# An encoder layer on one core: expert results scaled when copied, and gathered by adding DMAs onto x1

## The chip, the cores and the metric

The kernel runs on one core of a Trainium2 chip. The metric is device time in microseconds of one execution; it has three timed runs, and one further execution was profiled. Engines are called PE (TensorE), VectorE (DVE in the profile), ScalarE (ACT), POOL (GpSimd) and SP (SyncE).

## The reference, cut to what matters

One layer of a streaming encoder over 576 tokens (512 of a prompt, 64 of a sample) with a model width of 1024. A mixer (gated linear recurrence plus sparse attention) is followed by a layer norm, giving x1; then a hierarchical mixture of experts and a second layer norm:

```
g_w, e_w                       # per token: 1 of 4 groups, 2 of its 4 experts, weights of choice
combine = one_hot(group) * (g_w * e_w)
for each of 16 experts:        # D = 1024, F = 256
    h = silu(x1 @ w_gate) * (x1 @ w_up)
    y += (h * combine) @ w_down
out = layer_norm(alpha * x1 + y, ln2_g, ln2_b)      # alpha = 2 ** 0.25
```

All is float32. Each token has results of exactly two experts.

## The kernel before, in words

Everything lies in one function, `encoder_layer`, with one hand-written instruction stream per engine; semaphores order them, and nothing is planned by a scheduler. Tokens stand in five tiles (`NT`), four of 128 rows and one of 64 (`ROWS`). The mixer takes the first 560 us or so and is not touched.

**Routing.** VectorE finds each token's two experts (masks M1, M2) and its rank among the tokens of an expert. From one-hot ranks (`hot`) and PE products it gets `stok`, the list of up to `CAP` = 112 tokens of each expert. `weights_first` (from line 2128) begins the softmaxes and works out `dest` (lines 2136 to 2141), the row of each choice's result in `ys_d`; `weights_last` ends with the two weights of choice of each token in `cols[:, 8]` and `cols[:, 9]`. If an expert has more than 112 tokens, `flag` is set and every engine enters a slow extra stage under `If(over > 0)`; it isn't entered with these inputs.

**Expert loop**, e = 0 to 15. POOL gathers an expert's rows of x1 (line 1658). PE turns them (line 1165), multiplies with gate and up weights (1179), turns the hidden values (1188) and multiplies with the down weights (1202). Float32 precision comes from splitting each operand in a high part (ScalarE: ghi 1546, dhi 1562, xTh 1569, hTh 1583) and a low part (VectorE: glo 2165, dlo 2226, xTl 2231, hTl 2243), with three matmuls in place of one. PE's order within e is gate_up(e), tokens of e + 1, down(e - 1), turn(e). `result_copy` on ScalarE (line 1590) brings the result of e from PSUM to `ysb`, two buffers, and `store_y` (1595) writes it to `ys_d` in DRAM from ScalarE's queue. SP loads 3 MB of weights for each expert (lines 676 to 680) into four slots, each load behind a wait for the products that free its slot.

**Tail.** After expert 15's gate and up products SP reloads x1 into `xr` (line 716); VectorE scales it by alpha (2266) and builds diagonal tiles `dg` of the weights of choice (2286). PE adds xr for tiles 1 to 4 into PSUM by identity matmuls (`residual`, 1235). POOL's `gather_results` waits for all sixteen stores and then issues ten indirect gathers, tile by tile with both choices (1691), of 128 rows of 4 KB (64 for the last tile), into `yg`. PE multiplies each by its diagonal tile and adds (`results`, 1244); tile 0 is summed on VectorE (2304). For each tile VectorE takes the moments (2036 to 2039), an inverse root (2045 to 2047) and shift (2292); ScalarE normalises (1640); gain and bias go to POOL for tiles 0 and 1 (1704, 1708), to VectorE and POOL for tiles 2 and 3 (2296, 1708), and VectorE does all of tile 4 (2313, 2315). SP stores each tile as it is done (749).

```
            def gather_results(rows):
                for j in range(2):
                    pool.wait_ge(m_ys[j], 16 * NX // 2)
                pool.wait_ge(s_dest, 1)
                for i in range(NT):
                    r = ROWS[i]
                    for c in range(2):
                        pool.indirect_dma_start(yg[0:r, i, c, :], None, rows,
                                                bass.IndirectOffsetOnAxis(ap=dest[0:r, c, i:i + 1], axis=0)).then_inc(s_yg[i], 16)
```

Of the kernel before, what the change touches and what calls it, by code (L numbers as in the profile page):

```python
# [6 lines left out]
F32 = mybir.dt.float32  # L7
# [7 lines left out]
P = 128  # L15
# [41 lines left out]
CHUNKS = {"kt": 1, "br": 4}  # L57

# [86 lines left out]
POOL_GAINS = 2  # L145
DVE_NORMS = 1
# [13 lines left out]
def encoder_layer(nc, x_prompt, x_sample, cache_k, cache_v, cache_idx_k, state_hgrn, w_in, hg_norm_w,  # L160
# [21 lines left out]
    ys_d = nc.dram_tensor("ys_d", [NX * SLOT, D], F32).ap()  # L182

    with ExitStack() as ctx:
# [178 lines left out]
        dg = Area(ra.at - 5120)("dg", [P, 2, NT, P])  # L363
# [16 lines left out]
        yg = Area(0)("yg", [P, NT, 2, D])  # L380
# [20 lines left out]

        pp = ctx.enter_context(nc.psum_tensor("pp", [P, 4, 512], F32))
# [12 lines left out]
        total = lambda i: (xr[:, 0, :], pwf[0], pwf[1], ppf[0], ppf[1])[i]  # L415
# [118 lines left out]
        ys_v = ys_d.rearrange("(b s e) d -> e b s d", e=NX, b=BLOCKS)  # L534
# [39 lines left out]
        def _(sp):  # L574
# [126 lines left out]
            sp.wait_ge(s_x1d, 16 * NT)  # L701
# [13 lines left out]
            sp.wait_ge(m_gu, NX)  # L715
            sp.dma_start(xr[:, 0:4, :], x1_d[0:TP].rearrange("(i p) d -> p i d", p=P)).then_inc(s_xr, 16)
            sp.wait_ge(s_flag, 1)
            over = sp.value_load(flag[0:1, 0:1], min_val=0, max_val=1)
            with sp.If(over > 0):
# [6 lines left out]
                sp.wait_ge(m_ys[0], 16 * NX // 2)  # L726
                sp.wait_ge(m_ys[1], 16 * NX // 2)
                with sp.Fori(0, NX) as e:
                    for k in range(1, BLOCKS):
# [8 lines left out]
                        sp.dma_start(ys_v[e, k], ysb[0:CAP, 0, :]).then_inc(e_ys, 16)  # L738
# [4 lines left out]
            for i in range(NT):  # L743
                if i < NT - DVE_NORMS:
                    sp.wait_ge(s_out, i + 1)
                else:
                    sp.wait_ge(s_last, i + 1 - (NT - DVE_NORMS))
                dst = y_prompt[0, i * P:(i + 1) * P] if i < 4 else y_sample[0]
                sp.dma_start(dst, xr[0:ROWS[i], i, :]).then_inc(s_store, 16)
# [8 lines left out]
        def _(pe):  # L758
# [446 lines left out]

            expert_tokens(0)
            spin(6)
            for e in range(NX):
# [5 lines left out]
                expert_turn(e)  # L1214
            expert_down(NX - 1)
            over = pe.value_load(flag[0:1, 0:1], min_val=0, max_val=1)
            with pe.If(over > 0):
                pe.wait_ge(m_yc, NX)
# [10 lines left out]
                pe.wait_ge(m_yc, NX + NX * (BLOCKS - 1))  # L1229


            def residual(i):
                r = ROWS[i]
                for half in range(2):
                    pe.matmul(total(i)[0:r, half * 512:(half + 1) * 512], ident[0:r, 0:r], xr[0:r, i, half * 512:(half + 1) * 512],
                              start=True, stop=False)

            def results(i):
                r = ROWS[i]
                pe.wait_ge(s_dg, NT + 2 * i)  # L1240
                pe.wait_ge(s_yg[i], 32)
                for c in range(2):
                    for half in range(2):
                        mm = pe.matmul(total(i)[0:r, half * 512:(half + 1) * 512], dg[0:r, c, i, 0:r],
                                       yg[0:r, i, c, half * 512:(half + 1) * 512], start=False, stop=(c == 1))
                mm.then_inc(s_tx, 1)

            pe.wait_ge(s_dg, NT)
            pe.wait_ge(m_yc, NX)
            for i in range(1, NT):  # L1250
                residual(i)
            for i in range(1, NT):
                results(i)
# [3 lines left out]
        def _(act):  # L1257
# [264 lines left out]
            def deviation(i, ready, done):  # L1522
                act.wait_ge(ready, i + 1)
                r = ROWS[i] if done is s_sd2 else P
                act.activation(rstd[0:r, i:i + 1], mv[0:r, i, 1:2], ACT.Sqrt, bias=small[0:r, 1:2]).then_inc(done, 1)
# [59 lines left out]
            def result_copy(e):  # L1585
# [4 lines left out]
                act.activation(ysb[0:CAP, e % 2, :], ppf[1][0:CAP], ACT.Copy).then_inc(m_yc, 1)  # L1590

            def store_y(e):

                act.wait_ge(m_yc, e + 1)
                act.dma_start(ys_v[e, 0], ysb[0:CAP, e % 2, :]).then_inc(m_ys[e % 2], 16)
# [23 lines left out]
            for e in (NX - 2, NX - 1):  # L1619
                result_copy(e)  # L1620
                store_y(e)
# [747 lines left out]
```

## Time and profile before

| | |
|---|---|
| median of three runs | 794.53 us (793.48 to 795.81) |
| the profiled execution | 792.67 us |
| its span, first to last instruction | 790.8 us |
| PE busy | 737.5 us, 93% of the span |
| VectorE busy | 556.2 us, 70% |
| ScalarE busy | 391.9 us, 50% |
| POOL busy | 41.0 us, 5% |
| DMA | 131.97 MB, mean 167 GB/s |

Busy time of PE overlaps from one matmul to the next, so a busy PE is not a PE at its peak. A row of the timeline gives start, duration, engine, line, operation, output and inputs, shapes and count; in brackets stands how long the engine was idle before, and what ended that. A row of the chain gives start, duration and what was on the path; "issue" is time in which the engine waited for nothing that the profile shows. PEclk is the granted clock of PE as a share of 2.4 GHz.

### The profile page before, as it was taken

The page shows a single profiled execution, that of the slowest core. Times are in us where ns is not written, and L with a number is a line of the kernel's source. Part 1 is how long each engine was busy: PE and PEld are TensorE (multiplying, and loading weights), DVE is VectorE, ACT ScalarE, POOL GpSimd, SP SyncE. Part 2 cuts the span into 40 slices and gives each one's busy share as a digit, 9 for nine tenths or more (in the row PEclk, how much of TensorE's full clock was granted, in tenths as well). Part 3 has the DMA queues.
Part 4 walks back from the last instruction along what each step waited for, and adds up shares of the span by engine and source line. Part 5 has one row for each costly group of instructions (what it writes and reads, how often), then busy time and mean ns, then how long its engine had stood idle before and what let it go on. Part 6 is the DMA issues. An engine that isn't in the chain of part 4 may idle for free.

```text
span 790.8 us, 13410 instructions
## 1 busy us (share of the span) xinstructions
PE 737.5 (93%) x5289; PEld 640.9 (81%) x5289; DVE 556.2 (70%) x1027; ACT 391.9 (50%) x651; POOL 41.0 (5%) x39
## 2 busy tenths in 40 slices
PE   6999999999999899989999999999878999998974
PEld 5989999999999899977778989987666777776631
DVE  4144968788884999777754465574886999978656
ACT  4347762467525432255556532310326888878512
POOL 0000000000000000000000000000010000010056
PEclk8999999999999999999999999999979999999988
DMA  7332131121223324145020693560649999999673
GB/s 236 115 114 62 56 98 55 55 88 51 85 85 110 107 95 127 54 159 167 16 70 31 219 354 115 149 239 27 241 152 310 352 371 363 383 366 383 226 255 134
DMA packets 95408, 131.97 MB, mean 167 GB/s; under 512 B 10672, under 2 KB 77232, under 8 KB 95344
## 3 DMA queue, kind: packets, MB, share of 16 engines
q1 hardware_dynamic: 87632, 106.98, 40.8%
q0 software_dynamic: 3360, 12.06, 4.9%
q10 hardware_dynamic: 4352, 12.06, 3.9%
q8 instruction: 43, 0.70, 0.4%
q14 instruction: 21, 0.17, 0.1%
HBM read 111.13 MB, written 19.81 MB: 166 GB/s over the span
## 4 chain that ended last, share of the span: by engine, by line
PE 70%; DVE 13%; ACT 6%; DMA 5%; issue 5%; POOL 1%; SPq 0%; ACTq 0%; DVEq 0%; POOLq 0%
PE pp L828 27%; PE pw L1179 12%; PE pp L1026 5%; PE pp L1202 5%; PE pp L808 3%; PE pw L886 2%; ACT w_hi L1270 2%; DVE w_lo L1722 2%; PE pw L995 2%; PE pw L975 2%; PE pp L959 2%; PE pp L1165 1%; DMA xtok<-in_x_prompt_dram 1%; DMA yg<-ys_d,dest 1%; PE pp L784 1%
## 5 line engine op out<-in xcount | busy, mean ns | idle before, releaser
L828 PE MATMUL pp<-x_hi,w_hi 128*128 128x288 f32 (+1 forms) x608 | 188.0, 309 | 4.6 <-DVE w_lo L1722 3.2
L828 PE MATMUL pp<-x_lo,w_hi 128*128 128x288 f32 (+1 forms) x608 | 179.6, 295 | 0.0
L828 PE MATMUL pp<-x_hi,w_lo 128*128 128x288 f32 (+1 forms) x608 | 179.5, 295 | 0.0
L828 PEld LDWEIGHTS pp<-x_hi,w_hi 128*128 128x128 f32 (+1 forms) x608 | 115.0, 189 | 12.8 <-issue 9.8
L828 PEld LDWEIGHTS pp<-x_lo,w_hi 128*128 128x128 f32 (+1 forms) x608 | 113.9, 187 | 0.2
L828 PEld LDWEIGHTS pp<-x_hi,w_lo 128*128 128x128 f32 (+1 forms) x608 | 113.7, 187 | 0.0
L1722 DVE TENSOR_TENSOR w_lo<-w_raw,w_hi 128x2048 fp32r<-128x2048 f32 (+1 forms) x30 | 67.1, 2235 | 32.5 <-ACT w_hi L1270 32.2
L2165 DVE TENSOR_TENSOR glo<-wgu,ghi 128x1024 fp32r<-128x1024 f32 x64 | 76.7, 1219 | 7.7 <-ACT ghi L1546 7.7
L1546 ACT ACTIVATE ghi<-wgu 128x1024 fp32r<-128x1024 f32 x64 | 65.6, 1054 | 7.8 <-DMA wgu<-in_w_up_dram 7.8
L1179 PE MATMUL pw<-ghi,xTh 128*112 128x512 f32 x128 | 52.0, 406 | 8.0 <-issue 8.0
L1270 ACT ACTIVATE w_hi<-w_raw 128x2048 fp32r<-128x2048 f32 (+1 forms) x30 | 55.9, 1865 | 4.9 <-ACT gring L1306 4.1
L1658 POOL DMA_INDIRECT xg<-x_d,stok x16 | 16.7, 1045 | 696.2 <-DVE stok L2215 579.4
L1179 PE MATMUL pw<-glo,xTh 128*112 128x512 f32 x128 | 51.1, 399 | 0.0
L1179 PE MATMUL pw<-ghi,xTl 128*112 128x512 f32 x128 | 50.9, 398 | 0.0
L808 PE MATMUL pp<-w_hi,x_hi 128*128 128x256 f32 (+1 forms) x160 | 45.2, 282 | 0.0
L808 PE MATMUL pp<-w_hi,x_lo 128*128 128x256 f32 (+1 forms) x160 | 45.1, 282 | 0.0
L808 PE MATMUL pp<-w_lo,x_hi 128*128 128x256 f32 (+1 forms) x160 | 45.1, 282 | 0.0
L2226 DVE TENSOR_TENSOR dlo<-wd,dhi 128x1024 fp32r<-128x1024 f32 x30 | 35.4, 1221 | 10.9 <-ACT dhi L1562 10.9
L828 PE MATMUL pp<-y_hi,w_hi 128*128 128x288 f32 x128 | 38.0, 297 | 2.0 <-DVE gring L2005 2.0
L828 PE MATMUL pp<-y_hi,w_lo 128*128 128x288 f32 x128 | 37.7, 295 | 0.0
L1179 PEld LDWEIGHTS pw<-ghi,xTh 128*112 128x112 f32 x128 | 22.6, 177 | 17.2 <-issue 10.1
L1844 DVE TENSOR_REDUCE AT<-Gm 64x64 f32<-64x448 f32 x36 | 34.4, 957 | 0.9
(341 smaller groups left out, 1606.9 us busy)
## 6 DMA issues: line engine op xcount, KB each, us to landing
w_raw<-in_w_in_dram SPq DMA_DIRECT2D x23, 1024.0 KB, 5.3
wgu<-in_w_gate_dram SPq DMA_DIRECT2D x16, 1024.0 KB, 13.3
wgu<-in_w_up_dram SPq DMA_DIRECT2D x16, 1024.0 KB, 16.1
wd<-in_w_down_dram SPq DMA_DIRECT2D x16, 1024.0 KB, 14.7
ys_d<-ysb ACTq DMA_DIRECT2D x16, 448.0 KB, 6.9
gates_d<-gring ACTq DMA_DIRECT2D x16, 288.0 KB, 2.1
w_raw<-in_w_out_dram SPq DMA_DIRECT2D x4, 1024.0 KB, 6.9
gates_early<-gates_d SPq DMA_DIRECT2D x4, 576.0 KB, 4.1
```

What stands on the lines that cost most here:

```text
L808: mm = pe.matmul(pp[0:r, b, 0:GW], lx[:, k, part * P:part * P + r], rw[:, g % 2, k, :], start=(k == 0 and y == 0), stop=(k == last and y = ...
L828: mm = pe.matmul(pp[0:wide, b, 0:HT], lw, rx, start=(k == 0 and y == 0), stop=(k == last and y == 2))
L1026: mm = pe.matmul(pp[0:r, 2 * b + j // 2, GW * (j % 2):GW * (j % 2 + wide)], lx[:, k, i * P:i * P + r], w, start=(k == 0 and y == 0), stop= ...
L1179: mm = pe.matmul(pw[0:CAP, e % 2, :], lx[:, k, :], rw[:, k, :], start=(k == 0 and y == 0), stop=(k == KD - 1 and y == 2))
L1202: mm = pe.matmul(ppf[1][0:CAP, half * 512:(half + 1) * 512], lh[:, f, :], rw[:, half * 512:(half + 1) * 512], start=(f == 0 and y == 0), s ...
L1270: act.activation(w_hi(g)[:, :, 0:width], raw[:, g % RAW, :, 0:width], ACT.Copy).then_inc(s_wh, 1)
L1546: act.activation(ghi[e % 2][:, 2 * n:2 * n + 2, :], wgu[e % WS][:, 2 * n:2 * n + 2, :], ACT.Copy).then_inc(m_gh, 1)
L1658: pool.indirect_dma_start(xg[0:CAP, j, :], None, x1_d, bass.IndirectOffsetOnAxis(ap=stok[0:CAP, e:e + 1], axis=0)).then_inc(m_g[j], 16)
L1722: dve.tensor_tensor(w_lo(g)[:, :, 0:width], raw[:, g % RAW, :, 0:width], w_hi(g)[:, :, 0:width].bitcast(F32), ALU.subtract).then_inc(s_wl, 1)
L1844: ins = dve.tensor_reduce(AT[lo:lo + HALF, u % 2, lo:lo + HALF], Gm[lo:lo + HALF].rearrange("p l t -> p t l"), AX.X, ALU.add)
L2165: dve.tensor_tensor(glo[e % WS][:, 2 * n:2 * n + 2, :], wgu[e % WS][:, 2 * n:2 * n + 2, :], ghi[e % 2][:, 2 * n:2 * n + 2, :].bitcast(F32) ...
L2226: dve.tensor_tensor(dlo[e % WS][:, f, :], wd[e % WS][:, f, :], dhi(e)[f][:].bitcast(F32), ALU.subtract).then_inc(m_dl, 1)
```

## The change

`wsl` is a table, slot by expert, of weights of choice divided by alpha. PE makes it after expert 0 from `hot` (`slot_weights`, ten small matmuls). `result_copy` scales by it, with Identity in place of Copy. The layer norm is then taken of x1 + y / alpha, with its epsilon divided by alpha squared, so that x1 is not scaled.

Results of experts 0 to 13 (`EARLY`) go to `ye_d`, whose last row (`NONE`) is zero and is written at the start. x1 is loaded into `Gt` (`xo(i)`) after expert 13's gate and up products. POOL, once expert 13's store and x1 have landed, issues ten indirect gathers that add onto `xo(i)`: all first choices, then all second choices, each of these after the first of its tile has landed. Choices of experts 14 and 15 point at the zero row.

Results of experts 14 and 15 (`LATE`) stay on the chip, split in `yhi` and `ylo`. VectorE makes one-hot matrices `sel` of their tokens during experts 2 to 6 (`late_slots`), and PE adds `sel` times the results to each tile (`late`). For tiles 1 to 4 PE also adds `xo(i)` by identity matmuls (`gathered`); for tile 0 VectorE adds it.

The finding of destinations moves from `weights_first` to behind `tokens_low(0)`. `dg`, the alpha scaling, `residual`, `results` and the gathers into `yg` go. The extra stage for full experts is adapted and left out here.

```
+LATE = 2
+EARLY = NX - LATE
+NONE = EARLY * CAP
...
SP
+            sp.wait_ge(s_ones, 3)
+            sp.dma_start(ye_d[NONE:NONE + 1].rearrange("a (p f) -> (a p) f", p=HALF), AT[HALF:P, 0, 0:D // HALF]).then_inc(s_x1d, 16)
...
             expert_down(NX - 1)
-            sp.wait_ge(m_gu, NX)
-            sp.dma_start(xr[:, 0:4, :], x1_d[0:TP].rearrange("(i p) d -> p i d", p=P)).then_inc(s_xr, 16)
+            sp.wait_ge(m_gu, EARLY)
+            sp.dma_start(Gt[:], x1_d[0:TP].rearrange("(i p) d -> p i d", p=P)).then_inc(s_xr, 16)
...
PE
+            def slot_weights():
+                pe.wait_ge(s_wt.sem, s_wt.at(1))
+                for i in range(NT):
+                    for c in range(2):
+                        mm = pe.matmul(pw[:, 3, 288:288 + 2 * NX], hot[:, c, i, :], whl[:, c, i, :],
+                                       start=(i == 0 and c == 0), stop=(i == NT - 1 and c == 1))
+                mm.then_inc(s_wp.sem, 1)
...
                 expert_turn(e)
+                if e == 0:
+                    slot_weights()
...
+            def gathered(i):
+                r = ROWS[i]
+                pe.wait_ge(s_yg[i], 32)
+                for half in range(2):
+                    pe.matmul(total(i)[0:r, half * 512:(half + 1) * 512], ident[0:r, 0:r], xo(i)[0:r, half * 512:(half + 1) * 512],
+                              start=True, stop=False)
+            def late(i, j):
+                r = ROWS[i]
                 for half in range(2):
+                    at, end = half * 512, (half + 1) * 512
+                    if i == 0:
+                        pe.wait_ge(s_ylo.sem, s_ylo.at(1 if j == 0 else 2 + half))
+                    for part, y in enumerate((yhi, ylo)):
+                        mm = pe.matmul(total(i)[0:r, at:end], sel[0:CAP, j, i * P:i * P + r], y[0:CAP, j, at:end],
+                                       start=(i == 0 and j == 0 and part == 0), stop=(j == LATE - 1 and part == 1))
+                if j == LATE - 1:
+                    mm.then_inc(s_tx, 1)
+            pe.wait_ge(s_sel.sem, s_sel.at(1))
+            late(0, 0)
+            gathered(1)
+            late(1, 0)
+            late(0, 1)
+            late(1, 1)
+            for i in range(2, NT):
+                if i == NT - 1:
+                    pe.wait_ge(s_t0.sem, s_t0.at(1))
+                gathered(i)
+                for j in range(LATE):
+                    late(i, j)
...
ScalarE
-                act.activation(ysb[0:CAP, e % 2, :], ppf[1][0:CAP], ACT.Copy).then_inc(m_yc, 1)
+                if e == 0:
+                    act.wait_ge(s_wsl.sem, s_wsl.at(1))
+                act.activation(ysb[0:CAP, e % 2, :], ppf[1][0:CAP], ACT.Identity, scale=wsl[0:CAP, e:e + 1]).then_inc(m_yc, 1)
+            def late_high():
+                act.wait_ge(m_yc, NX - 1)
+                act.activation(yhi[0:CAP, 0, :], ysb[0:CAP, 0, :], ACT.Copy).then_inc(s_yhp.sem, 1)
+                act.wait_ge(m_y, NX)
+                for half in range(2):
+                    at, end = half * 512, (half + 1) * 512
+                    ins = act.activation(yhi[0:CAP, 1, at:end], ppf[1][0:CAP, at:end], ACT.Identity, scale=wsl[0:CAP, NX - 1:NX])
+                    ins.then_inc(m_yc if half else s_yhp.sem, 1)
...
-            for e in (NX - 2, NX - 1):
-                result_copy(e)
-                store_y(e)
+            result_copy(NX - 2)
+            late_high()
...
POOL
+            for j in range(2):
+                pool.wait_ge(m_ys[j], 16 * EARLY // 2)
+            pool.wait_ge(s_dest, 1)
+            pool.wait_ge(s_xr, 112)
+            for c in range(2):
+                for i in range(NT):
+                    r = ROWS[i]
+                    if c == 1:
+                        pool.wait_ge(s_yg[i], 16)
+                    pool.indirect_dma_start(xo(i)[0:r], None, ye_d, bass.IndirectOffsetOnAxis(ap=deste[0:r, c, i:i + 1], axis=0),
+                                            compute_op=ALU.add).then_inc(s_yg[i], 16)
...
VectorE
+            def late_slots(i):
+                r = ROWS[i]
+                if i == 0:
+                    link(dve.tensor_copy(stf[:], stok[:, EARLY:NX]))
+                link(dve.tensor_scalar(shift[:, i, :], stf[:], float(-P * i), None, ALU.add))
+                for j in range(LATE):
+                    ins = dve.tensor_scalar(sel[0:CAP, j, i * P:i * P + r], iota[0:CAP, 0:r], shift[0:CAP, i, j:j + 1], None, ALU.is_equal)
+                if i == NT - 1:
+                    ins.then_inc(s_sel.sem, 1)
...
             tokens_low(0)
+            choice_weights()
+            destinations()
             for e in range(NX):
                 if e >= 1:
                     hidden_low(e - 1)
                     for f in range(2):
                         down_low(e - 1, f)
+                if e == 1:
+                    slot_weights()
+                if 2 <= e < 2 + NT:
+                    late_slots(e - 2)
...
             hidden_low(NX - 1)
-            dve.wait_ge(s_xr, 112)
-            for i in range(NT):
-                r = ROWS[i]
-                dve.tensor_scalar(xr[0:r, i, :], xr[0:r, i, :], ALPHA, None, ALU.mult).then_inc(s_dg, 1)
+            late_low()
...
             for i in range(NT):
                 r = ROWS[i]
+                dve.wait_ge(s_tx, 2 * NT + i + 1)
                 if i == 0:
-                    dve.wait_ge(s_dg, NT)
                     dve.wait_ge(s_yg[0], 32)
-                    for c in range(2):
-                        link(dve.scalar_tensor_tensor(xr[:, 0, :], yg[:, 0, c, :], cols[:, 8 + c, 0:1], xr[:, 0, :], ALU.mult, ALU.add))
-                else:
-                    dve.wait_ge(s_tx, 2 * NT + i)
-                moments(i, total(i), r, s_v2)
+                    dve.tensor_tensor(xo(0), total(0), xo(0), ALU.add).then_inc(s_t0.sem, 1)
+                    dve.wait_ge(s_t0.sem, s_t0.at(1))
+                moments(i, total(i) if i else xo(0), r, s_v2, 1e-5 / ALPHA ** 2)
```

## Rows read from the trace of the kernel before

**Rows 1.** The page's first line.

```profile
span 790.8 us, 13410 instructions
```

**Rows 2.** The chain that ended last, from expert 15's result to the end: start, us, what.

```profile
750.87 1.03 ACT ysb L1590
...
751.93 3.08 DMA ys_d<-ysb
...
755.80 0.95 POOL yg L1691
...
764.67 8.47 DMA yg<-ys_d,dest
...
785.93 1.54 DVE xr L2315
```

**Rows 3.** The timeline of the tail: PE's first identity matmuls, VectorE's tiles.

```profile
754.69 6.29 PE L1235 MATMUL pw<-xr,ident 128*128 128x512 f32 x8 [3.85 <-DVE xr L2266]
...
762.27 2.60 DVE L2304 SCALAR_TENSOR_TENSOR xr<-yg,cols,xr 128x1024 f32<-128x1024 f32 x2 [6.02 <-DMA yg<-ys_d,dest]
...
764.91 1.42 DVE L2036 BATCH_NORM_STATS2 stats<-xr 128x6 f32<-128x512 f32 x2
...
767.76 0.21 DVE L2292 TENSOR_SCALAR nmr<-mv,rstd 128x1 f32<-128x1 f32 x1
...
776.98 1.43 DVE L2036 BATCH_NORM_STATS2 stats<-pp 128x6 f32<-128x512 f32 x2 [0.97 <-PE pp L1244]
...
780.90 1.41 DVE L2036 BATCH_NORM_STATS2 stats<-pp 64x6 f32<-64x512 f32 x2
```

**Rows 4.** Windows of 2 us: length, busy PE PEld DVE ACT POOL, PEclk, DMA share, GB/s.

```profile
736.00:738.00 2.00, 2.00 (x11) 1.42 (x10) 2.00 (x3) 1.32 (x4) 0.00 (x0) 1.00 0.07 27
...
748.00:750.00 2.00, 2.00 (x10) 1.48 (x10) 0.00 (x0) 0.00 (x0) 0.00 (x0) 1.00 1.07 410
...
756.00:758.00 2.00, 2.00 (x3) 0.71 (x3) 0.25 (x2) 0.00 (x0) 1.70 (x2) 0.50 0.32 35
...
760.00:762.00 2.00, 2.00 (x6) 0.91 (x5) 0.00 (x0) 0.00 (x0) 1.44 (x2) 1.00 0.97 340
```

**Rows 5.** The chain in the expert stretch: expert 1, a middle one, the last ones' waits.

```profile
598.66 7.35 PE pw L1179 x24
...
666.88 5.78 PE pw L1179 x24
...
704.95 0.80 issue
...
715.37 1.77 issue
...
726.64 1.44 issue
```

**Rows 6.** The timeline of the routing's end and the expert stretch, several engines.

```profile
575.12 1.27 DVE L2124 TENSOR_SCALAR hot<-iota,rk 128x128 fp32r<-128x128 f32 x6
...
576.44 1.45 PE L1072 MATMUL pw<-Mt,hot 128*128 128x16 f32 x6 [1.24 <-DVE hot L2124]
...
586.25 0.92 ACT L1569 ACTIVATE xTh<-pp 128x896 fp32r<-128x896 f32 x1 [4.54 <-PE pp L1165]
...
587.96 1.09 DVE L2231 TENSOR_TENSOR xTl<-pp,xTh 128x896 fp32r<-128x896 f32 x1
...
598.66 0.46 PE L1179 MATMUL pw<-ghi,xTh 128*112 128x512 f32 x1 [2.38 <-issue]
...
665.69 1.08 DVE L2231 TENSOR_TENSOR xTl<-pp,xTh 128x896 fp32r<-128x896 f32 x1
...
718.73 7.80 SPq L680 DMA_DIRECT2D wd<-in_w_down_dram  x2
...
738.96 0.32 ACTq L1595 DMA_DIRECT2D ys_d<-ysb  x1
```

**Rows 7.** Line 1640's Identity from PSUM: duration ns min/median/max, first and last start, forms.

```profile
L1640 ACT ACTIVATE xr<-pw,nmr,rstd x2: 1204/1204/1205, 772.6 to 776.0; 128x1024 f32<-128x1024 f32 x2
```

More of the change, by code:

```diff
@@ L1229, in _ @@
                 pe.wait_ge(m_yc, NX + NX * (BLOCKS - 1))
-            def residual(i):
+                pe.wait_ge(s_dg, 2 * NT + 3)
+            def gathered(i):
[5 more added lines that the diff above has]
+            def late(i, j):
                 r = ROWS[i]
                 for half in range(2):
-                    pe.matmul(total(i)[0:r, half * 512:(half + 1) * 512], ident[0:r, 0:r], xr[0:r, i, half * 512:(half + 1) * 512],
-                              start=True, stop=False)
-            def results(i):
-                r = ROWS[i]
-                pe.wait_ge(s_dg, NT + 2 * i)
-                pe.wait_ge(s_yg[i], 32)
-                for c in range(2):
[L1243 to L1253, printed above, removed]
+                    at, end = half * 512, (half + 1) * 512
[18 more added lines that the diff above has]
+                    late(i, j)
         @block.scalar
@@ L1524, in deviation @@
                 r = ROWS[i] if done is s_sd2 else P
-                act.activation(rstd[0:r, i:i + 1], mv[0:r, i, 1:2], ACT.Sqrt, bias=small[0:r, 1:2]).then_inc(done, 1)
+                eps = 2 if done is s_sd2 else 1
+                act.activation(rstd[0:r, i:i + 1], mv[0:r, i, 1:2], ACT.Sqrt, bias=small[0:r, eps:eps + 1]).then_inc(done, 1)
             def x1_copy(i):
@@ L1639, in _ @@
                     act.wait_ge(s_nmr, i + 1)
-                    act.activation(xr[:, i, :], total(i), ACT.Identity, scale=rstd[:, i:i + 1], bias=nmr[:, i:i + 1]).then_inc(s_z, 1)
+                    act.activation(xo(i), total(i) if i else xo(0), ACT.Identity, scale=rstd[:, i:i + 1], bias=nmr[:, i:i + 1]).then_inc(s_z, 1)
         @block.gpsimd
@@ new lines, in destinations, with choice_weights @@
+                link(dve.scalar_tensor_tensor(keep[:], early[:], float(-NONE), keep[:], ALU.add, ALU.mult))
+                dve.tensor_scalar(deste[:], keep[:], float(NONE), None, ALU.add).then_inc(s_dest, 1)
+            def choice_weights():
+                for c, m_ in enumerate((M1, M2)):
+                    ins = dve.tensor_tensor(wt[:, c], m_[:].rearrange("p i g e -> p i (g e)"),
+                                            cols[:, 8 + c, :].unsqueeze(2).broadcast_to([P, NT, NX]), ALU.mult)
+                link(ins)
+                flat = lambda t: t.rearrange("p c i e -> p (c i) e")
+                link(dve.tensor_scalar(flat(whl[:, :, :, 0:NX]), flat(wt[:]), 1.0 / ALPHA, None, ALU.mult))
+                dve.scalar_tensor_tensor(flat(whl[:, :, :, NX:2 * NX]), flat(wt[:]), 1.0 / ALPHA, flat(whl[:, :, :, 0:NX]).bitcast(F32),
+                                         ALU.mult, ALU.subtract).then_inc(s_wt.sem, 1)
@@ new lines, in slot_weights @@
+            def slot_weights():
+                dve.wait_ge(s_wp.sem, s_wp.at(1))
+                link(dve.tensor_copy(wlo[:], pw[:, 3, 288 + NX:288 + 2 * NX]))
+                dve.tensor_tensor(wsl[:], wlo[:], pw[:, 3, 288:288 + NX], ALU.add).then_inc(s_wsl.sem, 1)
+            def late_slots(i):
[7 more added lines that the diff above has]
+                    ins.then_inc(s_sel.sem, 1)
@@ new lines, in late_low @@
+            def late_low():
+                dve.wait_ge(s_yhp.sem, s_yhp.at(1))
+                dve.tensor_tensor(ylo[0:CAP, 0, :], ysb[0:CAP, 0, :], yhi[0:CAP, 0, :].bitcast(F32), ALU.subtract).then_inc(s_ylo.sem, 1)
+                for half in range(2):
+                    at, end = half * 512, (half + 1) * 512
+                    dve.wait_ge(m_yc if half else s_yhp.sem, NX if half else s_yhp.at(2))
+                    dve.scalar_tensor_tensor(ylo[0:CAP, 1, at:end], ppf[1][0:CAP, at:end], wsl[0:CAP, NX - 1:NX],
+                                             yhi[0:CAP, 1, at:end].bitcast(F32), ALU.mult, ALU.subtract).then_inc(s_ylo.sem, 1)
@@ L2332, in constants @@
     small[:, 1] = 1e-5
+    small[:, 2] = 1e-5 / ALPHA ** 2
     lower = (t[:, None] < t[None, :]).astype(np.float32)
```

109 lines of the change are left out of this document (71 added, 38 removed).

## The prediction

> **What bounds the kernel now.** I took the span from the page, 790.8 us [rows 1]. The change touches the end of the routing, the expert loop and what follows it, so I read the chain that ended last from its end backwards, then its expert stretch, then the timelines and windows that set the prices.
>
> The last stretch [rows 2] has four links in series. The copy of expert 15's result starts at 750.87; its store lands at 755.01 (751.93 + 3.08); POOL starts the first of ten gathers at 755.80, which is 0.79 after the landing; the gather that completes tile 3 lands at 773.14 (764.67 + 8.47). From there PE and VectorE work to 787.47 (785.93 + 1.54), and the last output lands 3.3 later, at the end of the span. VectorE does not wait for all the gathers: it starts on tile 0 at 762.27, just after that tile's two have landed [rows 3], and works through five tiles until 787.47 with some 3 us of waits between them.
>
> What paces the gathers is the transfer and not the issue. The eighth was issued at 764.67, so POOL issues one each 1.27 us ((764.67 - 755.80) / 7) [rows 2]. But between 762.25 and 773.14 the six gathers of tiles 1 to 3 landed: 1.82 us each. Meanwhile the DMA engines were busy 0.97 of the time, at 340 GB/s [rows 4]. So the first pair's 6.45 us (755.80 to 762.25) is 2.8 of start and landing plus twice 1.82.
>
> In the expert stretch there is hardly any slack beside PE: xTl of the next expert ends at 666.77 (665.69 + 1.08), PE's next gate and up products start at 666.88 [rows 5, 6]. That xTl stands behind the result copy on ScalarE and the weight splits on VectorE. Only the last experts have slack, where PE waited 0.80, 1.77 and 1.44 us for weights, 4.0 in all.
>
> **The change, part by part.**
>
> Before the experts. Finding the destinations moves from ahead of the weights of choice to behind tokens_low(0). xTl of expert 0 started at 587.96, while its input xTh was done at 587.17 (586.25 + 0.92) [rows 6]: about 0.8 us comes off. What VectorE does instead behind it (choice_weights and destinations, some twenty operations of 0.2 us, 4 us) fits into the time in which it waits for expert 0's silu: nothing, and at worst 1 us if that wait is shorter. The early store of the zero row goes through SP's queue while SP waits for its third weight group; it is a few kilobytes: nothing.
>
> In expert 0, PE gets ten small matmuls (slot_weights). Six such took 1.45 us, so ten take 2.4, and PE had been idle for 2.38 just there, ahead of expert 1 [rows 6]: nothing, with the token split of expert 1 as cover. The clock is an extra. The 24 gate and up products take 5.78 us, but took 7.35 in expert 1 [rows 5], behind that idle time; a PE kept busy may not lose the 1.6, and I put half of it, 0.8, to its credit.
>
> In the loop, fourteen result copies become Identity with a scale: 1.20 us by the nearest row [rows 7] against 1.03 [rows 2], 14 × 0.17 = 2.4. The late_slots and slot_weights operations on VectorE come between the weight splits: one comparison over 128 columns takes 0.21 (1.27 for six) [rows 6], ten of them 2.1, and with eight small ones of 0.2, 3.7 in all. As xTl is late next and PE waits for it, these 6.1 us are on the path; the cover is the 4.0 of waits for weights, and the 0.8 and 0.8 above. Sum: +0.6, between -1.5 (the loop hides the small operations) and +2.2 (the clock gives nothing and the waits only cover part).
>
> The gathers' start. Stores of experts 14 and 15 fall away; the gathers now wait for expert 13's, issued at 738.96, and for x1. The x1 load moves from behind expert 15's gate and up products to right behind the last weights: SP's queue is through with those at 726.53 (718.73 + 7.80), the weights have landed by 736 (the DMA share is then 0.07), and 2.1 MB at the 410 GB/s of this same load in its old place take 5.1 us [rows 4, 6]. It stands behind all weights in SP's queue, so it delays none, but it shares the engines with expert 13's store. Both are done at about 742.3, the store's landing comes at about 743.6, and 0.79 later, at 744.4, POOL starts; with the 0.6 it is 745.0. That is 10.8 us earlier than 755.80. So by the trace the gathers begin only while expert 15 is being finished.
>
> The adding gathers. No row shows one. Their number, ten, is as before, and each issue counts. The second choice's gather of a tile waits for the first to land; behind that wait on POOL stand only the other gathers, and when a tile's first lands at least two more are queued on the DMA engines, so the engines don't run dry and the wait costs nothing (at worst one landing, 2.8). An adding gather moves the same rows, so it cannot be under 1.82; it also has to read the 0.52 MB it adds onto. If that reading is free, it is 1.82. If it goes through the engines at the x1 load's 410 GB/s it is 1.28 more, 3.1. If it costs as much as the gather, 3.64. I take 3.1: the x1 load is the row that moves just these bytes. The first tile that PE asks for is tile 1, the seventh issue (four full gathers, a half one, then two): 2.8 + 6.5 × 3.1 = 23.0 us behind the start, at 768.0.
>
> From there to the end. PE's order puts gathered(1) and late(1, 0) ahead of late(0, 1), so even tile 0 stands behind tile 1's gathers. PE has then been idle for over 10 us; after 3.85 us of idle time ahead of 754.69 [rows 3] it ran at a granted clock of 0.50 (1.2 GHz), and at 1.00 (2.4 GHz) from 760 [rows 4]. Gathered(1) is four passes of fp32, 0.8 each by that row (6.29 for eight, the last of them already faster), so 3.4 us at the low clock; late(1, 0) is four matmuls of 0.24 at full clock (5.78 for 24) [rows 5], 1.9 at half, and late(0, 1) another 1.0: tile 0 is ready 6.4 behind tile 1's landing. VectorE then needs 1.3 for the addition (half of 2.60), 3.1 for each of tiles 0, 1 and 2 (764.91 to 767.97), 3.9 for tile 3 (776.98 to 780.90) and 6.5 for tile 4 (to 787.47) [rows 2, 3]: 21.0. At full clock PE needs some 3.6 us for a tile (four passes at half of 0.86, eight matmuls of 0.24), about VectorE's pace, so VectorE, 4 us behind from tile 0 on, hardly waits. With 3.3 for the last store: 6.4 + 21.0 + 3.3 = 30.7.
>
> What goes beside this costs nothing either way: the alpha scaling and the diagonal tiles on VectorE lay under the gathers, and the splits of the last results (late_high, late_low) end by about 754 under the new ones.
>
> **Sum.** 768.0 + 30.7 = 798.7, against 790.8: +7.9 us. The profiled execution took 792.67, 1.9 over its span; the median of the three runs is 794.53, and I carry the difference over to it: 802.4.
>
> **Rivals.** The addition is free (not slower). Then 745.0 + 2.8 + 6.5 × 1.82 + 30.7 = 790.3, -0.5 us, 794.0. It decides from 1.89 us for a gather, where the sum meets 790.8. For it: half of what an engine moves is a write, and reads may go beside; against: a DMA share of 0.97 leaves no room for more bytes.
>
> The addition doubles the transfer: 3.64 each, 802.2, +11.4, 805.9. For it: every row is read twice, and the engines were full. The Trainium skill (Collectives: The Full Stack, section on the bandwidth ceiling) says that an add in the DMA path halves the rate because both operands go through the same read side. By that rule the sum is this rival's; no row here shows an adding transfer.
>
> The issue sets the pace, at 1.27 us: tile 1's second gather is issued 7.6 behind the start and lands 4.1 later (2.8 + 1.27), so the sum is 787.4, -3.4, 791.1. Against it: the plain gathers already were slower than that. A PE that stays at 2.4 GHz would add to this by 2.7 us; the long idle time speaks against it.
>
> **How the numbers follow.** A measurement of this kernel tells about 0.3%, 2.4 us, from no change. I give the forecast 0.42, the doubling 0.18, the free addition 0.28 (of which 0.08 goes below the bound, by the lower end of the expert term), and the pace of the issue 0.12. Faster 0.20, same 0.20, slower 0.60. The range goes from 791 (issue) to 808 (a gather of 4.0); the forecast alone would be 798 to 805 (gathers of 2.4 to 3.5).
>
> **What would show it.** Right: the first adding gather starts near 745, PE's first late product of tile 1 near 768, consecutive landings 3 us apart, VectorE without work from 754 until PE has made tile 0. Wrong: landings 1.8 apart; the gathers starting far from 745; PE at full clock when tile 1 lands; or an expert loop whose end moves by more than 2 us.

## The result, and the profile after

The changed kernel is slower: 799.03 us, median of twenty runs, against 795.59 of the kernel before in the same session. The ratio is 1.0054, 95% interval 1.0040 to 1.0068, so 0.54% or 4.3 us. One of the changed kernel's twenty runs, 832.0 us at a granted clock of 0.832, does not count in the ratio. The profiled execution took 799.34 us with a span of 797.5, 6.7 more than the span of [rows 1]; that pair shows more than the ratio because the profiled execution of before (792.67) lay below its own kernel's median.

The difference has two halves. From the first gather's issue to the end of the span, before needed 35.0 us (755.80 to 790.8) and after needs 54.1 (743.41 to 797.5), 19.1 more. The gathers start 12.4 sooner. The rest is 6.7.

First the page's first line and the chain that ended last (start, us, what), which answers to [rows 1, 2, 5]:

```profile
span 797.5 us, 13460 instructions
```

```profile
599.28 7.34 PE pw L1219 x24
...
619.90 0.83 issue
...
639.77 0.66 issue
...
659.51 0.58 issue
...
738.05 4.62 DMA ye_d<-ysb
...
755.20 9.16 DMA Gt<-ye_d,deste
764.41 3.78 PE pw L1290 x4
768.19 2.96 PE pw L1302 x8
771.17 1.24 DVE Gt L2444
...
783.28 1.81 DVE Gt L2437
...
787.92 2.68 issue
...
792.63 1.54 DVE xr L2454
```

Lines in the kernel after: 1219 the gate and up products, 1746 the adding gather, 1290 PE's identity product of a gathered tile, 1302 the one-hot products, 2444 tile 0's addition on VectorE, 2437 the gain on VectorE, 1788 the bias on POOL, 2454 VectorE's last instruction for tile 4. In the runs further down the same lines stand a few numbers off. In the loop, the three waits of 4.0 us near its end are gone; waits of 0.83, 0.66 and 0.58 stand ahead of experts 3, 5 and 7 instead. In the tail, the path goes through the gather that completes tile 1 (landed at 764.36), then PE, and only then VectorE's tile 0.

The timeline of the same stretch, POOL and VectorE, answers to [rows 3]:

```profile
743.41 1.58 POOL L1746 DMA_INDIRECT Gt<-ye_d,deste  x1 [27.63 <-DMA ye_d<-ysb]
745.29 2.34 POOL L1746 DMA_INDIRECT Gt<-ye_d,deste  x1 [0.30 <-issue]
...
760.74 1.42 POOL L1746 DMA_INDIRECT xr<-ye_d,deste  x1 [0.30 <-issue]
...
771.17 1.22 DVE L2444 TENSOR_TENSOR Gt<-pw,Gt 128x1024 f32<-128x1024 f32 x1 [18.99 <-PE pw L1302]
...
783.28 1.81 DVE L2437 TENSOR_TENSOR Gt<-Gt,lnr 128x1024 f32<-128x1024 f32 x1
784.09 5.50 POOL L1788 TENSOR_TENSOR Gt<-Gt,lnr 128x1024 f32<-128x1024 f32 x2
787.75 2.93 DVE L2437 TENSOR_TENSOR Gt<-Gt,lnr 128x1024 f32<-128x1024 f32 x1
```

VectorE stands idle for 19 us ahead of tile 0. The gain multiply of tiles 2 and 3 takes 1.81 and 2.93 us while POOL works beside it (two additions of the bias take 5.50 us together there; the free ones take 2.34 each).

The windows answer to [rows 4] (stretch, length, busy PE PEld DVE ACT POOL, PEclk, DMA share, GB/s):

```profile
748.00:752.00 4.00, 2.94 (x13) 1.97 (x11) 2.42 (x3) 1.93 (x3) 3.39 (x3) 1.00 1.07 202
756.00:760.00 4.00, 0.00 (x0) 0.00 (x0) 0.00 (x0) 0.00 (x0) 3.39 (x3) 0.50 1.05 205
764.00:768.00 4.00, 3.59 (x5) 1.53 (x6) 0.00 (x0) 0.00 (x0) 0.00 (x0) 0.50 1.07 213
```

The DMA engines are as full as in [rows 4], but move 205 GB/s instead of 340. A gather of 128 rows carries 0.524 MB, so at 205 GB/s it takes 2.56 us, and at 340 it takes 1.54. The 1.82 us of the prediction are longer than that because they are a spacing of landings: over its stretch, 762.25 to 773.14, before moved 303 GB/s on the mean, and from 772 to 773 its DMA engines were only 0.41 busy.

### The profile page after: what moved, and what is told of

Read it like the earlier page. It is cut to its first block, busy times and chain, and to the rows that moved or that the text cites. A ratio compares the mean times of both kernels' runs of the same rounds, so it can differ in the third digit from the quotient of the medians.

```text
span 797.5 us, 13460 instructions
## 1 busy us (share of the span) xinstructions
PE 735.3 (92%) x5307; PEld 645.8 (81%) x5307; DVE 559.7 (70%) x1044; ACT 394.9 (50%) x653; POOL 49.4 (6%) x39
## 4 chain that ended last, share of the span: by engine, by line
PE 69%; DVE 14%; ACT 5%; DMA 5%; issue 4%; POOL 1%; SPq 0%; ACTq 0%; DVEq 0%; POOLq 0%
PE pp L868 27%; PE pw L1219 11%; PE pp L1066 5%; PE pp L1242 5%; PE pp L848 3%; PE pw L926 2%; ACT w_hi L1335 2%; DVE w_lo L1802 2%; PE pw L1035 2%; PE pp L1205 2%; PE pw L1015 2%; PE pp L999 1%; DMA xtok<-in_x_prompt_dram 1%; DMA Gt<-ye_d,deste 1%; POOL Gt L1746 1%
## 5 line engine op out<-in xcount | busy, mean ns | idle before, releaser
L2356 DVE TENSOR_TENSOR dlo<-wd,dhi 128x1024 fp32r<-128x1024 f32 x30 | 35.4, 1222 | 12.4 <-ACT dhi L1628 12.4
```

Of the source, the lines that this page charges most:

```text
L2356: dve.tensor_tensor(dlo[e % WS][:, f, :], wd[e % WS][:, f, :], dhi(e)[f][:].bitcast(F32), ALU.subtract).then_inc(m_dl, 1)
```

## The experiments

Each starts from the kernel after unless said otherwise. Theory at the outset: the addition costs transfer time, and everything in the tail waits behind tile 1's second gather because of PE's order. The kernel before ran beside each group. Its medians there were 793.92, 795.53 and 794.51 us, so ratios are compared, not microseconds.

**The gather without the addition.**

```
-                                            compute_op=ALU.add).then_inc(s_yg[i], 16)
+                                            ).then_inc(s_yg[i], 16)
```

> The ten gathers overwrite instead of adding, so the residual x1 and the first choice's row are left out of the output; the number of gathers, their rows, bytes and order stay. Theory (the addition itself costs transfer time: 0.524 MB a gather at some 205 GB/s, 2.56 us each): without it the gathers go at the kernel before's 1.82 us or a little above, the rate in the stretch behind their start rises from 205 to 300 GB/s or more, tile 1's pair lands 6.5 x 0.74 = 4.8 us sooner behind the first issue (16 instead of 21 us), and the time is 4 to 5 us shorter, about 794. Rival 1 (the issues on POOL pace the gathers, 1.85 us from one to the next): POOL's instructions keep their 1.5 us and tile 1's pair still lands 20 to 21 us behind the first issue; the time stays at 799. Rival 2 (the rate falls because experts' rows are still in flight or x1 in SBUF is being read, not through the addition): the rate stays near 205 GB/s and the time at 799.

Ratio 0.9991 (0.9967 to 1.0016), 0.63% or 5.0 us below after. Its windows, its first three issues on POOL and PE's start on gathered tile 1:

```profile
748.00:752.00 4.00, 1.94 (x9) 1.20 (x7) 1.58 (x3) 2.55 (x3) 3.09 (x4) 1.00 0.92 308
752.00:756.00 4.00, 1.05 (x2) 0.53 (x3) 0.00 (x0) 0.00 (x0) 1.60 (x2) 0.57 1.00 363
```

```profile
740.83 0.95 POOL L1746 DMA_INDIRECT Gt<-ye_d,deste  x1 [26.04 <-DMA ye_d<-ysb]
742.09 0.94 POOL L1746 DMA_INDIRECT Gt<-ye_d,deste  x1 [0.30 <-issue]
743.34 1.56 POOL L1746 DMA_INDIRECT Gt<-ye_d,deste  x1 [0.30 <-issue]
...
754.95 3.78 PE L1290 MATMUL pw<-Gt,ident 128*128 128x512 f32 x4 [5.01 <-DMA Gt<-ye_d,deste]
```

The rate goes back to 308 and 363 GB/s with the same rows, stores and order, so rival 2 falls. PE starts gathered tile 1 at 754.95, 14.1 us behind the first issue instead of 21.0; 16 had been expected, with 1.82 us for a plain gather. By the rates, the addition should cost 6.5 × (2.56 - 1.54) = 6.6 of these 6.9 us. The addition also lengthens the issue on POOL (1.54 us against 0.94). Rival 1 falls too: the last issue of after ended at 762.16, and the engines stayed full to 768. So in the profiles the addition costs 6.9 us up to tile 1's landing and 7.6 up to the end. It costs 5.0 in the ratio, as expected; the profiled run was the fastest of its ten.

**POOL leaves out its gain multiply.**

```
-                    pool.tensor_tensor(xo(i), xo(i), lnr[:, 2, :], ALU.mult).then_inc(s_ones, 1)
-                    pool.wait_ge(s_ones, i + 4)
```

> POOL's multiply by the gain is left out for tiles 0 and 1 (so their gain is left out of the output), which lets POOL's additions of the bias run earlier than VectorE's gain multiplies of tiles 2 and 3. Theory (VectorE's two gain multiplies, 1.81 and 2.93 us, are slow because POOL reads SBUF in an addition beside them): they go back to 1.2 us each, or only the one that still has an addition beside it stays long, and the time is 1.5 to 2.5 us shorter, about 797. Rival (they are slow from something in the changed tail that isn't POOL, such as the store's DMAs or the tile being the target of an adding gather): they stay at 1.8 and 2.9 us and the time stays at 799.

Ratio 1.0018 (0.9999 to 1.0037), 0.36% or 2.9 us below after. Both multiplies on VectorE are back, with no POOL addition beside them:

```profile
783.67 1.23 DVE L2435 TENSOR_TENSOR Gt<-Gt,lnr 128x1024 f32<-128x1024 f32 x1
787.55 1.23 DVE L2435 TENSOR_TENSOR Gt<-Gt,lnr 128x1024 f32<-128x1024 f32 x1
```

1.81 + 2.93 - 2 × 1.23 = 2.3 us: the theory's figure. The gathers were adding ones here too, and the stores went on, so the rival falls.

**Products first.**

```
             late(0, 0)
-            gathered(1)
             late(1, 0)
+            late(2, 0)
             late(0, 1)
             late(1, 1)
+            late(2, 1)
+            late(3, 0)
+            late(3, 1)
+            gathered(1)
+            pe.wait_ge(s_t0.sem, s_t0.at(1))
+            late(4, 0)
+            late(4, 1)
             for i in range(2, NT):
-                if i == NT - 1:
-                    pe.wait_ge(s_t0.sem, s_t0.at(1))
                 gathered(i)
-                for j in range(LATE):
-                    late(i, j)
```

(The start flag of the accumulation goes to each tile's first one-hot product, the stop flag and the count for VectorE to the gathered tile.)

> TensorE does the one-hot products of tiles 0 to 3 before any gathered tile, and adds each gathered tile behind them; nothing is left out and the gathers are as they were. Theory (tile 0 stands ready only behind tile 1's second gather, because TensorE's order puts gathered tile 1 ahead of tile 0's last product): VectorE takes tile 0 at its own pair's landing, 743.4 + 4.3 + 5.5 x 2.56 = 761.8 instead of 771.2; then either VectorE's 23 us follow (788 with the store, 10 shorter) or the later tiles are paced by TensorE at the low clock, 3.8 us a tile behind 764.4 (about 790, 8 shorter): 789 to 791 as a median. Rival 1 (tile 0's own landing, or the gathers as a whole, set the end, and the order does not matter): the time is within 2 us of 799. Rival 2 (the products, done in a block, delay something else, such as the stores of the last experts' results): tile 0 starts early but the end moves by under 4 us.

Ratio 0.9957 (0.9938 to 0.9977): 0.97% or 7.7 us below after, and faster than before. VectorE's first tile, and its wait for tile 1:

```profile
762.85 1.22 DVE L2448 TENSOR_TENSOR Gt<-pw,Gt 128x1024 f32<-128x1024 f32 x1 [10.79 <-DMA Gt<-ye_d,deste]
...
769.10 1.43 DVE L2120 BATCH_NORM_STATS2 stats<-pw 128x6 f32<-128x512 f32 x2 [1.93 <-PE pw L1290]
```

Tile 0 is taken at its own landing, 1 us later than expected and 8.3 sooner than in after. The gain is a little under the 8 to 10 us expected. So the order of PE's products was worth more than the whole loss.

**Pairs early**, on top of products first:

```
-            for c in range(2):
-                for i in range(NT):
+            for c, i in ((0, 0), (0, 1), (0, 2), (1, 0), (1, 1), (0, 3), (1, 2), (0, 4), (1, 3), (1, 4)):
```

> As the run before it (products first), and the ten gathers are issued so that tile 0's and tile 1's second rows come fourth and fifth. Nothing is left out. Theory (each gather takes 2.56 us of transfer and each tile waits for its own pair alone): tile 0's pair lands at 743.4 + 4.3 + 3.5 x 2.56 = 756.7, 5.1 us sooner than with products first alone; from there VectorE is ahead of the gathers, the last tile's pair lands at 770 to 772 and the end is that plus TensorE's 4 to 8 us at the low clock, some 6 us of VectorE and the 3.3 us store: 785 to 788 as a median, faster than both kernels. Rival (a second row's gather waits for the first row's to land, and the wait holds up the queue on POOL): the gathers spread out, the last pair lands later than 773 and the time is 790 or more.

A miss: 0.9960 (0.9937 to 0.9983), no better than products first. Tile 0 did come 4.4 us sooner behind the first issue, and PE starts on the last pair's tile at 771.48, as the theory had it, but the time was given back:

```profile
757.52 1.23 DVE L2447 TENSOR_TENSOR Gt<-pw,Gt 128x1024 f32<-128x1024 f32 x1 [5.72 <-DMA Gt<-ye_d,deste]
...
762.66 1.54 POOL L1749 DMA_INDIRECT Gt<-ye_d,deste  x1 [4.35 <-DMA Gt<-ye_d,deste]
766.50 1.42 POOL L1749 DMA_INDIRECT xr<-ye_d,deste  x1 [2.29 <-DMA xr<-ye_d,deste]
768.21 2.34 POOL L1787 TENSOR_TENSOR Gt<-Gt,lnr 128x1024 f32<-128x1024 f32 x1 [0.29 <-ACT Gt L1722]
...
773.35 3.00 DVE L2440 TENSOR_TENSOR Gt<-Gt,lnr 128x1024 f32<-128x1024 f32 x1
...
779.00 2.93 DVE L2440 TENSOR_TENSOR Gt<-Gt,lnr 128x1024 f32<-128x1024 f32 x1
```

The last two issues on POOL wait 4.35 and 2.29 us for the first rows of their tiles, as the rival had it, and POOL's own gain and bias work stands behind them. So it runs until VectorE reaches its gain multiplies, which take 3.00 and 2.93 us. In products first they had fallen between POOL's instructions and took 1.23 and 1.22. That is 3.5 of the 4.4 us; another 0.5 went into longer waits of VectorE for PE.

**Without contention**, on top of pairs early. The order of the gathers becomes (0,0), (0,1), (0,2), (1,0), (0,3), (1,1), (0,4), (1,2), (1,3), (1,4), choice first; tile 4's products go ahead of gathered tile 1; and for tiles 2 and 3 the gain, now right behind its own tile's moments, is taken from PSUM:

```
             def gains(i):
-                dve.wait_ge(s_z, i + 1)
-                dve.tensor_tensor(xo(i), xo(i), lnr[:, 2, :], ALU.mult).then_inc(s_zg, 1)
+                dve.scalar_tensor_tensor(xo(i), total(i), mv[:, i, 0:1], lnr[:, 2, :], ALU.subtract, ALU.mult).then_inc(s_zg, 1)
...
+                        act.activation(xo(i), xo(i), ACT.Identity, scale=rstd[:, i:i + 1]).then_inc(s_z, 1)
```

> Nothing is left out. Over the products-first, pairs-early kernel: the gather order puts tile 1's second row sixth and tile 4's first row seventh, so that no issue waits more than a landing or two; tile 4's products come ahead of gathered tile 1; and for tiles 2 and 3 VectorE multiplies by the gain straight out of PSUM (one SBUF operand instead of two), ScalarE then scales by the inverse root, POOL adds the bias. Theory (the 2.9 and 3.0 us of VectorE's gain multiplies come from POOL reading SBUF beside an instruction of two SBUF operands, and the rest of the tail waits for tile pairs at 2.56 us a gather and for TensorE at the low clock): the two instructions take 1.3 us each even with a POOL addition beside them, 3.4 us less; tile 1 is ready at 764.3 instead of 763.8 but tile 2 sooner, and the end is 3 to 5 us sooner than with pairs early alone: 786 to 788 as a median. Rival 1 (POOL's chain of six instructions of 2.3 us, which starts behind the last issue, sets the end): VectorE ends sooner but the time stays at 789 or more. Rival 2 (an instruction of VectorE beside POOL is slow whatever its operands): they take 2.5 us or more and the time stays at 790.

Ratio 0.9912 (0.9894 to 0.9930), 788.55 us against 795.53: 0.9% faster than before. The median is a little above the 786 to 788 expected. VectorE, POOL and PE:

```profile
763.79 3.78 PE L1290 MATMUL pw<-Gt,ident 128*128 128x512 f32 x4 [0.99 <-DMA Gt<-ye_d,deste]
...
767.61 1.44 DVE L2120 BATCH_NORM_STATS2 stats<-pw 128x6 f32<-128x512 f32 x2 [4.70 <-PE pw L1290]
...
772.49 1.28 DVE L2440 SCALAR_TENSOR_TENSOR Gt<-pp,mv,lnr 128x1024 f32<-128x1024 f32 x1
...
774.60 4.64 POOL L1792 TENSOR_TENSOR Gt<-Gt,lnr 128x1024 f32<-128x1024 f32 x2
...
776.45 1.28 DVE L2440 SCALAR_TENSOR_TENSOR Gt<-pp,mv,lnr 128x1024 f32<-128x1024 f32 x1
```

With one operand from PSUM, 1.28 us each in the middle of POOL's instructions, and those keep their 2.3: rival 2 falls, and rival 1 narrowly (788.55 against its 789 or more). Three things were changed at once; the durations show what one of them gave (5.93 us of gain multiplies became 2.56), and the other two are not told apart. What is left is VectorE's 4.70 us wait for tile 1, whose product took 3.78.

**The gap on PE filled**, on top of without contention; the products of tile 2 also move behind those of tiles 0 and 1, with the sixteen ahead of them:

```
+            for n in range(16):
+                pe.matmul(total(2)[:, 0:512], sel[0:CAP, 0, 2 * P:3 * P], yhi[0:CAP, 0, 0:512], start=True, stop=True)
             late(2, 0)
```

> As the kernel without contention, and TensorE does sixteen products more (0.23 us each, 3.7 us), into the bank of tile 2's total and overwritten by that tile's first product, between tile 1's and tile 2's products, so that it has no gap of more than half a microsecond between expert 15 and gathered tile 1. Nothing is left out. Theory (gathered tile 1 takes 3.8 us and not 1.9 because the granted clock had fallen to 0.50 behind the 1.9 us gap, and VectorE's 4.7 us wait for it holds the rest): the granted clock stays at 1.00 from 752 to 768, gathered tile 1 takes 1.9 us, VectorE's wait falls from 4.7 to 2.8 us, and the end is 1.5 to 2 us sooner: a stretch of 41.5 to 42 us from the first gather's start to the end of the span, where the kernel without contention has 43.4. Rival 1 (the clock falls all the same, from something other than the gap): 43.4 again. Rival 2 (POOL's six instructions behind the last issue set the end as soon as VectorE is sooner): TensorE and VectorE are sooner but the end moves by under 1 us.

The windows, of without contention and then of this one:

```profile
760.00:764.00 4.00, 3.01 (x9) 1.34 (x9) 2.46 (x8) 1.35 (x2) 1.54 (x1) 0.60 1.05 200
764.00:768.00 4.00, 4.00 (x5) 1.26 (x6) 0.39 (x1) 0.19 (x1) 1.98 (x2) 0.55 1.05 206
```

```profile
760.00:764.00 4.00, 2.31 (x10) 1.16 (x9) 2.00 (x8) 1.54 (x2) 1.54 (x1) 1.00 1.07 203
764.00:768.00 4.00, 2.49 (x6) 0.87 (x5) 1.99 (x6) 0.29 (x1) 2.43 (x2) 1.00 1.06 204
```

PE's wait that was to be filled, in without contention, and its waits in this run:

```profile
759.87 0.45 PE L1303 MATMUL pw<-yhi,sel 112*64 112x512 f32 x1 [1.88 <-DVE Gt L2447]
```

```profile
763.61 1.98 PE L1290 MATMUL pw<-Gt,ident 128*128 128x512 f32 x4 [1.69 <-DMA Gt<-ye_d,deste]
767.10 1.98 PE L1290 MATMUL pp<-Gt,ident 128*128 128x512 f32 x4 [1.51 <-DMA Gt<-ye_d,deste]
```

The clock stayed at 1.00, and gathered tile 1 took 1.98 us instead of 3.78, so rival 1 falls. The mean granted clock of the whole execution agrees: 0.978 to 0.981 in the six runs, against 0.972 to 0.979 in the six of without contention. That the gap of 1.88 us by itself let the clock fall is not shown. The expectation had no gap over half a microsecond, but PE still waited 1.69 us ahead of gathered tile 1 and 1.51 behind it, and the clock did not fall; nor did it behind a wait of 2.38 us ahead of expert 1 in the second profile of before (further down). What the run shows is that more work on PE ahead of the gathered tiles went with a clock that stayed up.

But the end hardly moved: 43.2 us from the first issue to the end of the span, where it was 43.4 and 41.5 to 42 had been expected, and a ratio of 0.9906 (0.9877 to 0.9936). Most of the clock's gain was lost to the transfer. Here tile 1's second gather came 21.2 us behind the first issue, 1 later than in the run before, for a reason that is open; PE waited 1.51 us for tile 2's rows and 1.17 for tile 3's, and the engines were full to 768. POOL's six instructions ran without a break from 766.99 to 781.1, so the limit of rival 2, whose figure (under 1 us) came out, stands close behind.

**The loop, three looks**, with one profiled run each. The measure is the stretch from the first gate and up product to the end of expert 15's. In after it is 152.65 us (589.79 to 742.44), in the profile of before 154.20 (589.15 to 743.35).

```
-                link(dve.tensor_scalar(shift[:, i, :], stf[:], float(-P * i), None, ALU.add))
-                for j in range(LATE):
-                    ins = dve.tensor_scalar(sel[0:CAP, j, i * P:i * P + r], iota[0:CAP, 0:r], ...
+                for again in range(2):
+                    link(dve.tensor_scalar(shift[:, i, :], stf[:], float(-P * i), None, ALU.add))
+                    for j in range(LATE):
+                        ins = dve.tensor_scalar(sel[0:CAP, j, i * P:i * P + r], iota[0:CAP, 0:r], ...
+                    if again == 0:
+                        link(ins)
```

> The kernel after with the one-hot selections of the late experts made twice over (VectorE's work in experts 2 to 6 grows by another 3.7 us or somewhat more), nothing left out. The measure is the stretch from the first gate/up product to the end of expert 15's: 152.7 us in the kernel after, 154.2 before. Theory of the forecast (what VectorE does more in the loop lies on its chain and shows in the end but for the weights' waits that it covers): 152.7 + 3 to 4 = 156 or more. Rival (VectorE has about 1 us idle in each expert, ahead of the down weights' low part, and the work falls into that): under 153.7, 1 us or less longer.

154.61 us, 2.0 longer: neither. The chain's waits (start, us, what) show it:

```profile
618.70 1.55 issue
...
639.53 1.15 issue
...
659.98 0.99 issue
```

VectorE's busy time grew by 3.0 us, and two thirds of that came onto the path; the rest fell into its idle time ahead of the down weights' low part.

```
-                act.activation(ysb[0:CAP, e % 2, :], ppf[1][0:CAP], ACT.Identity, scale=wsl[0:CAP, e:e + 1]).then_inc(m_yc, 1)
+                act.activation(ysb[0:CAP, e % 2, :], ppf[1][0:CAP], ACT.Copy).then_inc(m_yc, 1)
```

> The kernel after with the fourteen results copied without their weights (the weighting of experts 0 to 13 is left out of the output); the copies are of the kind before, some 1.03 us instead of 1.11. Theory (ScalarE's copies are no limit, the loop is set elsewhere): from the first product to the end of expert 15's gate/up 152.7 us within 0.3, as in the kernel after, and the gathers and the tail as there. Rival (the scaled copy costs the loop its 0.08 to 0.17 us an expert): 151.3 or less.

152.63 us: the theory's. A scaled copy takes 1.11 us, an unscaled one 1.02. The waits ahead of experts 3, 5 and 7 are 0.27 us shorter together without the scale, and a wait of 0.61 that after does not have stands ahead of expert 14, so the stretch as a whole gained nothing.

> The kernel before, unchanged, once more with a profile. If the loop's 154.2 us (first product to the end of expert 15's gate/up) and the three waits for weights near its end are its steady state, they come again within 0.5 us, and the 1.5 us by which the kernel after's loop is shorter belongs to the change; if they came by chance, the stretch is 152.7 to 153.5 here. The tail of before from expert 15's gate/up to the end of the span (47.4 us) comes again within 0.5 us in either case; the wait of the kernel before for the store of its last result decides that.

Neither half came again. The loop took 151.44 us (589.67 to 741.11) and the tail 49.9, while the span was 791.0, nearly that of [rows 1]. Chain and window:

```profile
599.16 5.80 PE pw L1179 x24
...
713.50 1.77 issue
...
724.83 0.97 issue
...
763.81 9.63 PE pw L1244 x16
```

```profile
764.00:768.00 4.00, 4.00 (x5) 1.63 (x6) 1.70 (x7) 1.53 (x2) 2.33 (x3) 0.50 1.03 420
```

In the profile of before the low clock fell on expert 1 (7.35 us) [rows 5] and the products of the gathered tiles (line 1244) ran at 1.00. Here expert 1 took 5.80 and those products began at 0.50. Of the 2.76 by which the two loops differ, 1.55 is expert 1 and 1.27 the weight waits, to within 0.1.

All together, in us from the first gather's issue, from one profile each (the ratios are those of all runs):

| kernel | VectorE takes tile 0 | end of span | ratio to before |
|---|---|---|---|
| before | 6.5 | 35.0 | 1 |
| after | 27.8 | 54.1 | 1.0054 |
| without the addition | 20.2 | 46.5 | 0.9991 |
| no gain multiply on POOL | 27.9 | 52.0 | 1.0018 |
| products first | 19.8 | 47.0 | 0.9957 |
| pairs early | 15.4 | 46.7 | 0.9960 |
| without contention | 15.0 | 43.4 | 0.9912 |
| gap on PE filled | 15.7 | 43.2 | 0.9906 |

## Why the prediction was right, and where it was off

799.03 us lies in the range given, 3.4 below the forecast. The sign and the mechanism held: the gathers start early, the adding transfer is slower, and PE's order holds tile 0 behind tile 1. The forecast was +7.9 us; the ratio says +4.3. Against the forecast's end of 798.7 the span's 797.5 is made up of four differences.

**Gathers' start:** 745.0 forecast, 743.41 measured, -1.6. The relation was right (landing of expert 13's store, then 0.74 us), the loop's +0.6 was not (its own terms add up to +0.5). The result copies, put at 2.4 us by [rows 7], took 1.11 us each, and the stretch was no longer with their scale than without it (152.65 and 152.63). VectorE's 3.7 us showed as some 2.1 us of waits. All 4.0 of the weight waits went. 2.1 - 4.0 is close to the 1.55 by which the loop is shorter. This holds against the profile of before; against its second profile, where expert 1 ran at full clock, the loop is 1.2 longer. The step that failed was to put every microsecond of ScalarE and VectorE on the path.

**Clock credit of 0.8 in expert 0:** nothing. The ten small products took at most 1.3 us and not 2.4, and expert 1 took 7.34 all the same; in the second profile of before it took 5.80 without them. In all nine profiles with the change's loop it took 7.2 to 7.4.

**xTl of expert 0:** +0.8 claimed. From the start of the token turn to the first product it took 3.92 and 3.51 us in the two profiles of before, and 3.24 in nearly every kernel with the change's loop, so 0.3 to 0.7 came. In the profile of after the turn itself took 1.62 instead of 0.99 and ate it.

**The adding gather:** 3.1 us forecast, 2.56 by the measured rate, the term that was mis-sized. By the same measure a plain gather takes 1.54 and not 1.82, and the addition 1.02 and not 1.28. Part of that came back as a longer start: tile 1's pair landed 20.95 behind the first issue and not 23.0, -2.0. The doubling (3.64, or 3.08 as twice 1.54) is refuted by the 205 GB/s: 0.60 of the 340 before, and 0.57 to 0.67 of the 308 to 363 of the run without the addition. The Trainium skill (Collectives: The Full Stack, section on the bandwidth ceiling) states its half for the reduce-scatter of a collective. Carried over to this transfer, as the prediction weighed it, that rule does not agree with the trace. The free addition is refuted by the same rows. The pace of the issue is refuted because the engines were full beyond the last issue.

**Tile 0 ready behind tile 1's landing:** 6.4 forecast (its own terms add up to 6.3), 6.8 measured (764.36 to 771.17), +0.4. The low clock was there (0.50), and gathered tile 1 took 3.78.

**VectorE:** 21.0 forecast, 23.0 measured (771.17 to 794.17), +2.0. The prediction took the durations of before, where POOL waited for VectorE's gain multiplies. A VectorE that starts late meets a POOL that is still at work, and loses 2.3 us. The Trainium skill (SBUF — State Buffer, section "Who interferes with whom") says that a VectorE instruction with two inputs from SBUF contends with a GpSimd instruction that reads SBUF, and one with a single such input does not, outside the two-port modes that the section names. The rows agree on both: 1.22 against up to 3.00 us, and 1.28 for the form with one operand in PSUM.

-1.6 - 2.0 + 0.4 + 2.0 = -1.2, which is 798.7 to 797.5. That the sum came so close is in part luck: it had 3.6 us too much up to tile 1's landing and 2.4 too little behind it. The rest of the difference between +7.9 and +4.3 is the kernel before. Its runs in the three sessions of experiments went from 789.67 to 798.49, and its two profiles put the low clock in different places. That its longer executions have it in more places is only an inference, since none of them was profiled; their mean granted clock is lower, though (0.971 at 797.30 us, 0.976 at 790.35, in the first of those sessions).

## What to carry over

When work is put behind a transfer, look at the order of the engine that consumes it: an early item that shares an in-order queue with a late one waits for the late one, and moving a few lines was worth more here (7.7 us) than the transfer's own price (5.0). An operation that is moved against another engine's work should be costed with the neighbour that it will have, not with the one that it had. And a second gain in the same tail need not add up: with the pairs early, and again with the gap filled, what one engine won was given back by the next limit.

## What the runs showed of the hardware that was not expected

An indirect gather that adds in SBUF moves 205 GB/s at full engines where a plain one moves 308 to 363, and POOL needs 1.54 us to issue one instead of 0.94. Two SBUF operands on VectorE beside a POOL addition stretch a multiply from 1.22 to 3.00 us and POOL's 2.34 to 3.2, so both lose. In one run the granted clock fell from 1.00 to 0.50 about a microsecond after a wait of 1.88 us on PE; with sixteen throwaway products ahead of it, it stayed at 1.00 through waits of 1.69 and 1.51 us. And the kernel before reached nearly the same span twice, 790.8 and 791.0, with the low clock once in expert 1 and once in the products of the gathered tiles.
